# Input scaled before the constants' rows, the input in two loads, attention planes filled later, and filler products on TensorE in the opening

### What does this kernel compute?

```python
mod = jax.nn.silu(c) @ w_ada[l] + b_ada[l]          # (1, 6*1024)
shift1, scale1, gate1, shift2, scale2, gate2 = jnp.split(mod[:, None, :], 6, axis=-1)
h = rms_norm(x, norm1_g[l]) * (1.0 + scale1) + shift1
x = x + gate1 * mixer_sublayer(h, ...)              # p = h @ w_in, conv branch and attention branch
h = rms_norm(x, norm2_g[l]) * (1.0 + scale2) + shift2
x = x + gate2 * moe_sublayer(h, ...)                # 64 experts, 8 per token
```

### What does the change do?

`x` is loaded in two halves, the first ahead of `c`. ScalarE runs a square root on a constant early. VectorE computes the scaled input before it copies the constants' rows. GpSimd fills the attention planes after the first bias addition of the ada steps instead of before. TensorE gets four groups of products of `ones` and `ident` into a bank that nothing reads there: 30 after the transpose of `c`, 4 ahead of mod piece 0, 2 ahead of the second `mod_columns`, 5 behind it.

```diff
@@ sync
-            sp.dma_start(crow, c[0].rearrange("(k p) -> k p", p=PART)).then_inc(c_in, 16)
+            for t in range(TH):
+                sp.dma_start(xs[:, t, :], x[0, t * PART:(t + 1) * PART, :]).then_inc(x_in[t], 16)
+                if t == 0:
+                    sp.dma_start(crow, c[0].rearrange("(k p) -> k p", p=PART)).then_inc(c_in, 16)
             sp.dma_start(bada[0:PART:32, :, :], b_ada[0].rearrange("(q k n) -> q k n", q=4, k=3)).then_inc(bada_in, 16)
-            sp.dma_start(xs[:, :, :], x[0].rearrange("(t p) d -> p t d", p=PART)).then_inc(x_in, 16)
@@ gpsimd
-            link(pool.memset(misc[:, :], 0.0))
-            for t, rows in ((AU, 32), (BU, 0)):
-                for par in range(2):
...
             for j in range(8):
                 q, i = divmod(4 + j, 3)
                 pool.wait_ge(adac_ready, j + 1)
                 pool.tensor_tensor(adac[32 * q:32 * q + 1, j % 2, :], adac[32 * q:32 * q + 1, j % 2, :],
                                    bada[32 * q:32 * q + 1, i, :], ALU.add).then_inc(adac_pool, 1)
+                if j == 0:
+                    pool.wait_ge(adac_pool, 1)
+                    link(pool.memset(misc[:, :], 0.0))
+                    for t, rows in ((AU, 32), (BU, 0)):
+                        for par in range(2):
+                            a = t[64 * par + rows:64 * par + rows + HEADS, :, :]
+                            pool.affine_select(out=a, in_=a, compare_op=ALU.not_equal, fill=1.0, base=-par,
+                                               pattern=[[-2, KC], [0, SEQ]], channel_multiplier=1).then_inc(aug_zero, 1)
+                            pool.wait_ge(aug_zero, (1 if t is BU else 0) * 2 + par + 1)
@@ scalar
             a.activation(sc[:, :], bank[5][:, 0:KD], ACT.Silu).then_inc(sc_ready, 1)
+            a.wait_ge(cst, 2)
+            a.activation(st2[:, 12:13], ones[:, 0:1], ACT.Sqrt)
...
-            a.wait_ge(x_in, 16)
             for t in range(TH):
+                a.wait_ge(x_in[t], 16)
                 a.activation(h1[:, t, :], xs[:, t, :], ACT.Square, accum_out=st2[:, t:t + 1]).then_inc(ss_ready, 1)
@@ vector
+            v.wait_ge(ss_ready, TH)
+            rstd()
+            rstd2(1)
+            for t in range(TH):
+                v.tensor_scalar(h1[:, t, :], xs[:, t, :], st2[:, 14 + t:15 + t], None, ALU.mult).then_inc(h1_ready, 1)
+
             v.wait_ge(rowsT, 1)
...
-            v.wait_ge(ss_ready, TH)
-            rstd()
-            rstd2(1)
-            for t in range(TH):
-                v.tensor_scalar(h1[:, t, :], xs[:, t, :], st2[:, 14 + t:15 + t], None, ALU.mult).then_inc(h1_ready, 1)
@@ tensor
             tr(bank[5][:, 0:KD], crow, ident[0:KD, 0:KD]).then_inc(cT_in, 1)
+
+            def keep_warm(b, n):
+                for _ in range(n):
+                    mm(b[:, 3 * PART:4 * PART], ones[:, :], ident[:, :], start=True, stop=True)
+
+            keep_warm(bank[7], 30)
...
             pe.wait_ge(scpad_ready, 1)
+            keep_warm(bank[7], 4)
             mod_piece(0)
...
             mod_columns(0)
             mod_piece(1)
+            keep_warm(bank[MOD_B[3]], 2)
             mod_columns(1)
+            keep_warm(bank[MOD_B[3]], 5)
```

More of the change, by code:

```diff
@@ L242, in hybrid_conformer_fox_moe_block @@
         dn_in = [sem(f"dn_in{i}") for i in range(NW)]
-        x_in, row_in, vec_in, n2_in, bada_in, wf_in, bf_in, rw_in, rb_in, out_done = map(sem, (
-            "x_in", "row_in", "vec_in", "n2_in", "bada_in", "wf_in", "bf_in", "rw_in", "rb_in", "out_done"))
+        x_in = [sem(f"x_in{t}") for t in range(TH)]
+        row_in, vec_in, n2_in, bada_in, wf_in, bf_in, rw_in, rb_in, out_done = map(sem, (
+            "row_in", "vec_in", "n2_in", "bada_in", "wf_in", "bf_in", "rw_in", "rb_in", "out_done"))
         upad_zero, gates_ready, wf_zero, fpart_done, fpart_out = map(sem, (
@@ L249, in hybrid_conformer_fox_moe_block @@
         dve_chain, act_chain = sem("dve_chain"), sem("act_chain")
-        rowsT, rows_out, sc_ready, adac_ready, adac_pool, ada_scaled, cT_in, c_in = map(sem, (
-            "rowsT", "rows_out", "sc_ready", "adac_ready", "adac_pool", "ada_scaled", "cT_in", "c_in"))
+        rowsT, rows_out, sc_ready, adac_ready, adac_pool, cT_in, c_in = map(sem, (
+            "rowsT", "rows_out", "sc_ready", "adac_ready", "adac_pool", "cT_in", "c_in"))
         ada_done, ada2_out = map(sem, ("ada_done", "ada2_out"))
@@ L261, in hybrid_conformer_fox_moe_block @@
             "qkstat", "qkrstd", "qkb_done", "qk_ready"))
-        gsig_ready, u_ready, conv_step, f_step = map(sem, ("gsig_ready", "u_ready", "conv_step", "f_step"))
+        conv_step = sem("conv_step")
         zf_ready, lf_ready, aug_ready = map(sem, ("zf_ready", "lf_ready", "aug_ready"))
```

### What does the profiler show before the change?

One profiled execution on the slowest core, in us unless ns is written; L12 is line 12 of the kernel. 1 busy time (PEld: TensorE's weight loads), 2 busy tenths in 40 slices (PEclk: granted clock), 3 DMA queues, 4 the chain that ended last, 5 costly groups with the idle time before them and its releaser, 6 DMA issues.

```text
span 694.8 us, 9936 instructions
## 1 busy us (share of the span) xinstructions
PE 653.3 (94%) x3395; PEld 371.9 (54%) x3395; DVE 305.9 (44%) x696; ACT 171.2 (25%) x311; POOL 32.7 (5%) x67
## 2 busy tenths in 40 slices
PE   1899999999999999999999999999999989998896
PEld 0568865888877479545444454444444334442342
DVE  1248966998448667543323223232222321222224
ACT  2020124212140141123322223322223222231221
POOL 7001010000000101000000000000000000000001
PEclk9899999999999999999999999999999999998999
DMA  8999989133423304989999999999999999999692
GB/s 298 387 387 373 390 301 364 31 118 112 164 97 121 121 3 155 429 358 424 419 430 419 422 422 424 423 427 417 427 422 426 426 422 434 422 427 423 238 423 79
DMA packets 43452, 225.87 MB, mean 325 GB/s; under 512 B 3536, under 2 KB 3568, under 8 KB 29718
## 3 DMA queue, kind: packets, MB, share of 16 engines
q1 hardware_dynamic: 41832, 224.43, 80.1%
q10 hardware_dynamic: 1582, 0.94, 0.5%
HBM read 224.31 MB, written 1.05 MB: 324 GB/s over the span
## 4 chain that ended last, share of the span: by engine, by line
PE 79%; DMA 14%; DVE 3%; issue 1%; ACT 1%; SPq 1%; ACTq 0%; POOL 0%; DVEq 0%; POOLq 0%
PE bank L1321 15%; PE bank L1727 14%; DMA raw<-n_w_experts_gate_up_dram 13%; PE bank L1707 10%; PE bank L1737 5%; PE bank L1640 5%; PE bank L1617 5%; PE bank L1715 4%; PE bank L1477 4%; PE bank L1517 4%; PE bank L1367 2%; PE bank L1540 2%; DMA work<-in_k_norm_g_dram 1%; PE bank L1606 1%; PE bank L1278 1%
## 5 line engine op out<-in xcount | busy, mean ns | idle before, releaser
L1321 PE MATMUL bank<-work,ring 128*128 128x256 f32 x512 | 118.5, 388 | 1.8 <-ACT work L563 1.8
L1321 PEld LDWEIGHTS bank<-work,ring 128*128 128x128 f32 x512 | 97.7, 194 | 19.9 <-issue 6.4
L1727 PE MATMUL bank<-raw,hT 128*32 128x512 f32 x832 | 96.5, 617 | 10.1 <-DMA raw<-n_w_experts_gate_up_dram 10.1
L1707 PE MATMUL bank<-raw,hT 128*128 128x512 f32 x224 | 99.6, 597 | 2.2 <-DMA raw<-n_w_experts_gate_up_dram 2.0
L1192 DVE TENSOR_TENSOR sg<-sg,bank 128x256 f32<-128x256 f32 x27 | 11.3, 420 | 147.6 <-ACT sg L729 147.6
L1707 PEld LDWEIGHTS bank<-raw,hT 128*128 128x128 f32 x224 | 41.6, 190 | 58.8 <-issue 56.0
L1727 PEld LDWEIGHTS bank<-raw,hT 128*32 128x32 f32 x832 | 27.6, 113 | 76.9 <-issue 76.9
L1640 PE MATMUL bank<-y,ST 128*128 128x512 f32 x216 | 64.7, 422 | 0.5 <-DVE y L1203 0.5
L729 ACT ACTIVATE sg<-bank 128x256 f32<-128x256 f32 x27 | 17.2, 635 | 193.8 <-PE bank L1727 97.8
L1178 DVE TENSOR_SCALAR SI<-iota,place,wt 128x32 f32<-128x32 f32 (+2 forms) x106 | 28.6, 313 | 56.3 <-issue 56.3
L913 DVE SCALAR_TENSOR_TENSOR work<-work,convc 128x256 f32<-128x256 f32 x120 | 51.0, 494 | 0.1
(11 more groups left out here) (307 smaller groups left out, 580.4 us busy)
## 6 DMA issues: line engine op xcount, KB each, us to landing
raw<-n_w_experts_gate_up_dram SPq DMA_DIRECT2D x53, 2048.0 KB, 16.1
raw<-in_w_experts_down_dram SPq DMA_DIRECT2D x53, 1024.0 KB, 17.1
ring<-in_w_ada_dram SPq DMA_DIRECT2D x12, 2048.0 KB, 18.5
ring<-in_w_in_dram SPq DMA_DIRECT2D x8, 2048.0 KB, 13.6
ring<-in_w_out_dram SPq DMA_DIRECT2D x2, 2048.0 KB, 7.9
ring<-in_w_in_dram SPq DMA_DIRECT2D x2, 1024.0 KB, 19.0
ring<-in_w_attn_out_dram SPq DMA_DIRECT2D x1, 2048.0 KB, 8.6
ring<-in_w_conv_out_dram SPq DMA_DIRECT2D x1, 2048.0 KB, 7.5
```

The source lines that it names most:

```text
L1321: ins = mm(b[:, at:at + SEQ], w[:, k, m * PART:(m + 1) * PART], h1T[:, k, :], start=(k == 0), stop=(k == KD - 1))
L1707: ins = mm(psU[:, :], hT[:, k, :], wg[:, k, :], start=(k == 0), stop=(k == KD - 1))
L1727: ins = mm(psU[c:c + 32, :], hT[:, k, c:c + 32], w_gu(s)[:, k, :], start=(k == 0), stop=(k == KD - 1))
```

### How long did it take before?

| what | value |
|---|---|
| median of three runs (lowest, highest) | 697.88 us (695.46, 699.57) |
| span of the profiled execution | 694.8 us |
| TensorE busy in 0 to 10, 10 to 20, 20 to 30 us | 0.24, 5.24, 7.76 us |
| TensorE busy in 100 to 150, 150 to 200, 200 to 260 us | 49.14, 49.38, 59.03 us |
| VectorE busy in 60 to 80, 80 to 100, 100 to 150 us | 19.39, 18.04, 37.31 us |
| bytes moved in 20 to 60 us | 386 to 387 GB/s, engines' share 1.05 |
| wait of TensorE for the constants' rows | 10.9 us, until 13.38 us |
| scaled input ready: end of the second of VectorE's products into `h1` | 19.77 us |
| planes: fill with zero, then four selects on GpSimd | 1.80 us from 11.49, 4.65 us from 13.44 |
| two small VectorE instructions in that time (L808, L810), one after them (L811) | 0.65, 0.98, 0.16 us |

### What was predicted before the run?

From about 50 us a chain of weight stream, VectorE's ada sums and GpSimd was taken to run level with TensorE; the 5 us opening gain nearly vanishes there, chain 0 to 2 us later, summing to minus 0.5: 697.4 us, between 692.0 and 702.0.

### Faster or slower?

Run time stayed within half a per cent, up by 0.29%.

| | before | after |
|---|---|---|
| median of 20 runs (lowest, highest) | 696.17 us (694.09, 699.78) | 698.37 us (695.45, 700.23) |
| ratio, with its 95% interval | | 1.0029 (1.0017 to 1.0041) |
| span of the profiled execution | 694.8 us | 695.7 us |
| TensorE waits for the constants' rows | 10.9 us, until 13.38 us | 1.2 us, until 15.57 us |
| scaled input ready | 19.77 us | 17.02 us |

The kernel became slower by 0.29%, 2.0 us by the ratio (a ratio here is estimated from all the runs and is not exactly the quotient of the two medians, which lie 2.2 us apart). TensorE leads by 1.83 us at 42 us and is 0.98 us late at 90 us; that lateness is still 0.98 us at 220 us and 1.05 us at 280 us. So the part of it that the traces show arose between 42 and 90 us.

The account below looks back on a forecast made before the run.

Parts of the forecast that it names:

- The lead of TensorE in the opening: TensorE's opening, summed at 34 us: about 5 us earlier than in the kernel before.
- The stretch at half clock: TensorE's 16 records at 27.61 us: from 6.55 us at half clock to 4.0, saving 2.6 us.
- The first mod piece: Mod piece 0 on TensorE: 3.64 us before, 1.92 for the same work later; warm it saves 1.7 us.
- The transposes of the scaled input: Gap ahead of these transposes shortens by about 1 us, as the input no longer waits behind constants' copies or GpSimd's selects.
- the rows' arrival at 13.38 us: TensorE's opening wait for the constants' rows was taken to last until 13.38 us.
- fillers were to cost nothing: TensorE's opening wait: 30 fillers, 7 us warm or 15 cold, free if ended before rows and weights land.
- That the lead is given back at the fifth ada product: TensorE arrives there 5 us early and waits for GpSimd's addition ending at 89.09 us; nearly all gain gone.
- That the second sum's weights come no earlier: Weights of VectorE's second ada sum, awaited until 54.40 us: no earlier, the stream being full at 386 GB/s.
- The fill beside the sum: Planes' fill from near 51 us, 6.5 us long, some 3 beside the second sum: pinned chain 0 to 2 us later.
- The slower rival: Fill delays chain 2 us; wait before fifth ada product halves clock, 2.6 us: 702.5 us; slower by over 0.5% 0.13.

### Why was the prediction right or wrong?

The prediction was 697.4 us, no difference to speak of against 697.88, with a slight gain (minus 0.5 us) as the sum. Measured were 698.37 against 696.17 us, slower by 0.29%. The time lay in the range and within 0.5%, but the direction was wrong.

**The main cause.** GpSimd's fill of the attention planes, moved behind its first ada addition, runs beside VectorE's second ada sum and stretches it from 6.00 to 8.00 us. From that sum to the fifth ada product, at which TensorE meets the result, nothing has slack, and TensorE waits there for 2.03 us. With the fill put back and all else kept, the sum takes 6.00 us and the kernel 694.75 us, 0.9978 (0.9963 to 0.9993) of the kernel before; with nothing changed but the fill's place it takes 699.43 us, 1.0047 (1.0029 to 1.0064).

**The lead of TensorE in the opening (predicted: 5 us at 34 us).** The way was right, the size was not: 1.84 us. Four terms make it up, counted from start to start. The stretch at half clock went, 6.55 to 3.69 us, 2.9 us where 2.6 were put down; that the fillers did it is not shown, as the three traces with fillers have 3.69 us there, and those without have 6.55, 5.37 and, with only the fill moved, 3.69 us. The first mod piece was to fall from 3.64 to 1.92 us and took 3.52, 0.2 us for the 1.7: the clock fell to half again in it. It fell there in two of the three traces with fillers; in the third, with the fill put back, the piece took 1.92 us, after a longer idle time (2.9 us against 1.2), so what decides it is open. The transposes of the scaled input gained 0.5 us where 1 was put down: the input was ready 2.75 us earlier, at 17.02 us, but TensorE was in the first mod piece until 20.7 us. And that mod piece started 1.75 us later, which was left out of the sum. I took the rows' arrival at 13.38 us as given, but `c` now stands behind half of `x` and arrives at 4.34 and not 2.25 us; ScalarE issues the rows' loads only after the transpose of `c`, so the first goes out at 4.62 and not 2.54 us, and the rows land at 15.57 us. Of these 2.2 us TensorE feels some 0.9, since before it waited 1.18 us more for weights; the other 0.8 us are the four fillers that stand behind the rows, though fillers were to cost nothing.

**That the lead is given back at the fifth ada product (predicted: nearly all).** That it is given back is right, but 0.80 of the 1.83 us went already at the first ada product, at 50 us, and the rest in the 2.03 us ahead of the fifth. Without the fillers TensorE was 2.6 us later at 42 us and the kernel took 698.88 us, 1.0031 of before, as with them; with the fifth product put behind the next projection unit, where its addition is long done, the kernel took 695.81 us, 0.9994 of before.

**That the second sum's weights come no earlier (predicted, as the stream was full already).** Wrong by 1.10 us: 53.30 against 54.40 us. From 20 us on the stream was as full as before (386 to 388 GB/s), but it was not full in the first 6 us: 162 GB/s before, 210 with the first half of `x` loaded first. TensorE's lead, which frees the buffers earlier and has the loads issued up to 1.8 us earlier, does not explain it. In the four traces with `x` loaded so, the first 6 us have 210 to 230 GB/s and the weights land 0.7 to 1.1 us earlier, one of them with TensorE 0.7 us late at 42 us; with only the fill moved, 160 GB/s and TensorE 3.4 us ahead, they land 0.15 us earlier. That the order of the loads does it is argued from these traces, and was not tested by itself.

**The fill beside the sum (predicted: 0 to 2 us on the chain).** This is the step that failed. The mechanism was named, and its price was taken from small instructions, 0.5 to 0.8 us each; it measured 2.00 us, the upper end, in three traces with the fill there, and 2.70 us in the one without fillers. I put it into the range and not into the likeliest case: minus 0.5 us in sum, where 2.00 less 1.10 us would have given about plus 0.9 us, which is about what the trace has (0.98). The page "SBUF — State Buffer" of the Trainium skill, section "Who interferes with whom", states the rule: a VectorE instruction with two SBUF inputs contends with a GpSimd one that reads SBUF, and the port pair that the two share is an exclusive lock. By that rule each of the sum's seven later steps (two SBUF inputs) beside a select (which reads and writes the planes) waits for it, and the trace agrees: a step beside a select took 1.42 and 1.43 us, 0.78 us without, and both long ones ended 0.55 us after their select had.

**The slower rival (half clock again behind the new wait, 702.5 us).** Half of it came: the chain was late. The other half, the clock, did not: the granted clock is 1.00 from 50 to 112 us, behind an idle time of 2.03 us too, and the 32 records after it took 7.07 us as before.

**What stays open.** The traces have 0.98 us at 90 us and no more of it to the end (695.7 against 694.8 us), while the medians lie 2.2 us apart. Most of this is which execution was traced: the one of the change took 697.58 us, 0.8 us less than its median of 698.37, and the one of the kernel before some 696.7 us, 0.5 us more than its median of 696.17 (an estimate: its span, and the 1.9 us by which time exceeds span in the change's traced run). With the fill alone moved the trace has 1.94 us at 90 us and 2.6 us at the end, and the medians 2.8 us. The two comparisons that change only the fill's place gave 3.3 and 3.6 us, with 2 us at the low end of their uncertainty; whether the fill costs more than the wait of 2.0 us was not found.

### What carries over to other kernels?

Work that is moved out of an engine's crowded opening lands beside something. Before it is called free, look at which engine it slows there and whether the chain there has slack; here each VectorE step that met a GpSimd select took some 0.65 us longer, and 3.5 us of selects beside the sum cost it 2.00 us. When an engine is made faster, follow its lead to the next place where it meets another engine's result: if that result came just in time before, the lead ends there, and moving the meeting point costs one line. A load put ahead of a small one delays whatever is issued only after the small one has arrived; here it also filled the stream sooner.

### What did the runs show of the hardware?

- The fillers' first 6 us ran at half pace: 11 records in each 2 us from 6 to 10 us, 21 in the 2 us from 12 to 14 us, though the records of the granted clock read 1.00 there throughout:

```profile
6.00:8.00 2.00, 2.00 (x11) 2.00 (x11) 1.00 1.00 371
8.00:10.00 2.00, 2.00 (x11) 2.00 (x10) 1.00 1.04 396
10.00:12.00 2.00, 2.00 (x17) 2.00 (x17) 1.00 1.08 378
12.00:14.00 2.00, 2.00 (x21) 2.00 (x20) 1.00 1.10 349
```

  These are windows of the changed kernel for the fillers' line alone (TensorE, weight loads, clock, DMA share, GB/s). So here, at the start of the launch, the counts tell the pace, and the column does not. The Trainium skill's page "TensorE: Matmul & The Clock Gate", section "What's actually happening", has the idle engine start at 1.2 GHz by default, and these counts agree.

- Whether a stretch at half clock comes at all differed from one trace to another with little change in the work ahead of it. The first mod piece took 3.52 us with the change and 1.92 us with the fill put back, though TensorE had been idle for 1.2 us ahead of it in the one and for 2.9 us in the other. The first `w_in` products took 6.55 us before and 3.69 us with only the fill moved, where nothing warmed TensorE. One trace does not tell what fillers are worth.
